# Order and form of the first two products of a long single-core kernel, and the engine that issues its stores

### What does this kernel compute?

```python
def hybrid_mixer(h, w_in, ...):
    proj = h @ w_in
    z, xbc, dt_raw, q, k, v, g, gk_lr, gate_ssd, gate_gla = _split_cols(proj, IN_SPLIT_SIZES)
    xbc = jax.nn.silu(causal_depthwise_conv(xbc, ssd_conv_w, ssd_conv_b))
    ...
    dt = jax.nn.softplus(dt_raw.astype(f32) + ssd_dt_bias.astype(f32))      # 64 columns
    ...
    gk = jax.nn.log_sigmoid((gk_lr @ gla_gk_w + gla_gk_b).astype(f32)) / GLA_GATE_NORMALIZER   # gk_lr: 16 columns
    ...
    merged = (jax.nn.sigmoid(gate_ssd + gate_bias[0]) * branch_ssd
              + jax.nn.sigmoid(gate_gla + gate_bias[1]) * branch_gla)
    return merged @ w_out
```

### What does the change do?

Four things change. The first block of the stream is now a 512-column block of `w_in`; the 80 columns are the second block, and in it the weight tile (80 columns) is the standing factor and the 256 tokens move, so that its result has the 80 columns on the partitions. It is copied by ScalarE, stored turned, and dt is turned back by two transposes from SBUF. x is turned by quarters: the first quarter ahead of the first piece, the others after pieces 0, 1 and 2. Ten products of zeros run on TensorE while the first loads are under way, and SyncE holds its third piece until the second quarter of x has landed. The stores of blocks are issued by GpSimd, as soon as both halves are copied, and no more by ScalarE.

```diff
@@ schedule
-    block(lambda q: w_dt(q) + w_gk(q), 0, KT, SSD_H + GLA_R, "dram", "shared", 0).before = [("start",)]
-    beside(into(COL_BC), "shared", at=0)
-    for j in range(1, 2 * SSD_G * SSD_N // BLK):
+    into(COL_BC).before = [("start",)]
+    block(lambda q: w_dt(q) + w_gk(q), 0, KT, SSD_H + GLA_R, "shared_in")
+    beside(into(COL_BC + BLK), "shared", at=0)
+    for j in range(2, 2 * SSD_G * SSD_N // BLK):
         into(COL_BC + j * BLK)
@@ tensor
+        def turn_input(n):
+            pe.wait_ge(*load[n]["x", n])
+            for t in range(NT):
+                k = 2 * n + t
+                if k >= 4:
+                    pe.wait_ge(*start.dve["lo", k - 4])
+                turn(4 + k % 4, xin[:, t, n * BLK:(n + 1) * BLK]).then_inc(*start.pe("turned", k))
+
         def at_start():
-            for n in range(NB):
-                pe.wait_ge(*load[n]["x", n])
-                for t in range(NT):
-                    k = 2 * n + t
-                    if k >= 4:
-                        pe.wait_ge(*start.dve["lo", k - 4])
-                    turn(4 + k % 4, xin[:, t, n * BLK:(n + 1) * BLK]).then_inc(*start.pe("turned", k))
-            pe.wait_ge(*start.dve["lo", 7])
+            pe.wait_ge(*start.dve["zeros"])
+            for _ in range(WARM):
+                pe.matmul(bank[7][:, 0:P], drained[:, 1, 0, 0:P], drained[:, 1, 0, 0:P], start=True, stop=True)
+            turn_input(0)
             yield
+        def shared_columns(b, q):
+
+            p = b.first + q
+            r = p % SPLIT_RING
+            pe.wait_ge(*split_lo[p])
+            o = bank[2 * b.half][0:b.n, 0:S]
+            for k in range(b.per):
+                xk = b.tile(q, k)
+                a, z_ = q == 0 and k == 0, q == b.pieces - 1 and k == b.per - 1
+                pe.matmul(o, w_lo[:, r, k, 0:b.n], x_hi[:, xk, :], start=a, stop=False)
+                pe.matmul(o, w_hi[:, r, k, 0:b.n], x_hi[:, xk, :], start=False, stop=False)
+                op = pe.matmul(o, w_hi[:, r, k, 0:b.n], x_lo[:, xk, :], start=False, stop=z_)
+            op.then_inc(*summed(p))
+
         def ssd_shared():
+            yield 5
+            pe.wait_ge(*drain_act[start_of["shared_in",].number])
+            for t in range(NT):
+                op = pe.transpose(bank[6][:, t * SSD_H:(t + 1) * SSD_H], drained[0:SSD_H, 1, 0, tokens(t)],
+                                  ident[0:SSD_H, 0:SSD_H])
+            op.then_inc(*shared.pe("dt"))
@@ tensor, stream
+            if b.number == 0 and q % 2 == 0:
+                pe.wait_ge(*start.dve["lo", q + 1])
...
+                if b.kind == "shared_in":
+                    shared_columns(b, q)
+                    beside.reach(p, b.every)
+                    continue
...
+                if b.number == 0 and q < NB - 1:
+                    turn_input(q + 1)
@@ scalar
             for k in range(8):
+                if k % 2 == 0:
+                    convert(k // 2)
                 act.wait_ge(*start.pe["turned", k])
                 high(4 + k % 4, 4 * (k // 2), k % 2).then_inc(*start.act("hi", k))
...
         def ssd_shared():
-            yield 6
-            act.wait_ge(*stored[0][0])
+            yield 2
             act.dma_start(tri, i["causal"]).then_inc(*load[0]("tri"))
-            act.dma_start(t_a, rows(dram["shared"])[:, :, 0:SSD_H]).then_inc(*load[0]("t_a"))
...
         def store(b):
 
-            if b.kind == "dram":
-                act.wait_ge(*drain_act[b.number])
-                act.wait_ge(*drain_dve[b.number])
-                to = rows(dram[b.info[0]])[:, :, b.info[1]:b.info[1] + b.n]
-                act.dma_start(to, drained[:, b.half, :, 0:b.n]).then_inc(*stored[b.half](b.number))
@@ vector
         def at_start():
+            dve.memset(drained[:, 1, 0, 0:P], 0.0).then_inc(*start.dve("zeros"))
             for k in range(8):
+                if k % 2 == 0:
+                    convert(k // 2)
                 dve.wait_ge(*start.act["hi", k])
                 lower(4 + k % 4, 4 * (k // 2), k % 2).then_inc(*start.dve("lo", k))
@@ gpsimd
+        def sends(some):
+
+            for b in some:
+                pool.wait_ge(*drain_act[b.number])
+                if b.kind == "shared_in":
+                    pool.dma_start(dram["shared"], drained[0:b.n, b.half, 0, 0:S]).then_inc(*stored[b.half](b.number))
+                    continue
+                pool.wait_ge(*drain_dve[b.number])
+                to = rows(dram[b.info[0]])[:, :, b.info[1]:b.info[1] + b.n]
+                pool.dma_start(to, drained[:, b.half, :, 0:b.n]).then_inc(*stored[b.half](b.number))
...
+        sent = [b for b in blocks if b.kind == "dram"]
+        sends([b for b in blocks if b.kind == "shared_in" or b.kind == "dram" and b.info[0] == "proj"])
+        for l in range(LAYERS):
+            sends([b for b in sent if b.info[0] in ("proj2", "latent") and b.info[-1] == l])
+            biases(l)
@@ sync
         for p, (b, q) in enumerate(places):
             slot = p % RAW_RING
+            if p == 2:
+                sp.wait_ge(*load[1]["x", 1])
```

More of the change, by code:

```diff
@@ L34 @@
 CONV_T = 6
+WARM = 10
 GLA_H, GLA_K, GLA_V, GLA_C, GLA_R = 4, 256, 512, 64, 16
@@ L412, in emit @@
         "proj": scratch("proj", [S, N_IN]),
-        "shared": scratch("shared", [S, SSD_H + GLA_R]),
+        "shared": scratch("shared", [SSD_H + GLA_R, S]),
         "proj2": scratch("proj2", [S, N_IN2]),
@@ L433, in emit @@
     stored = [tally(f"stored{n}", 16) for n in range(2)]
+    branch_out = [tally(f"branch{n}_out", 16) for n in range(2)]
     load = [tally(f"load{n}", 16) for n in range(4)]
@@ L456, in both_landed, with sent_off @@
     def both_landed(b):
-        return [stored[n][c.number] for n in range(2) for c in [last_store(b, n)] if c is not None]
+        return [sent_off(c) for n in range(2) for c in [last_store(b, n)] if c is not None]
+    def sent_off(c):
+        return (branch_out if c.kind == "ssd_branch" else stored)[c.half][c.number]
     def last_store(b, half):
-        done = [c for c in blocks[:b.number + 1] if c.half == half and c.kind in ("dram", "ssd_branch")]
+        done = [c for c in blocks[:b.number + 1] if c.half == half and c.kind in ("dram", "shared_in", "ssd_branch")]
         return done[-1] if done else None
@@ L468, in drained_by @@
     def drained_by(b):
+        if b.kind == "shared_in":
+            return drain_act[b.number]
         return drain_dve[b.number] if b.own is None else edge.dve["sum", b.own, b.info[1], NT - 1]
@@ L506, in emit @@
     room = Room()
-    low = room(NT, GLA_R)
     lowt = room(S)
@@ L690, in turned_lower @@
                     turn(7, halves[n % 2][:, t, :]).then_inc(*turned.pe("turned", m))
[L692 to L698, removed]
         def gla_head(h):
             yield GLA_STEP["gk"]
-            pe.wait_ge(*turned.dve["low"])
-            if h:
+            if h == 0:
+                pe.wait_ge(*load[2]["low"])
+                pe.wait_ge(*ssd.dve["out", SSD_G - 1])
+            else:
                 pe.wait_ge(*gla.act["cross", h - 1])
@@ L870, in tensor @@
         stages = {"start": at_start, "shared": ssd_shared, "ssd": ssd_group, "lower": turned_lower,
-                  "gla_begin": gla_begin, "gla": gla_head, "heads_o": turn_heads_o, "sum_begins": nothing,
+                  "gla_begin": nothing, "gla": gla_head, "heads_o": turn_heads_o, "sum_begins": nothing,
                   "edge": nothing, "skew": nothing, "latents": latents, "grouped": grouped,
@@ L1145, in gla_begin @@
             act.wait_ge(*side_out["heads_y", SSD_G - 1])
-            act.dma_start(low, rows(dram["shared"])[:, :, SSD_H:SSD_H + GLA_R]).then_inc(*load[2]("low"))
+            act.wait_ge(*turned.dve["ones"])
+            act.wait_ge(*stored[1][start_of["shared_in",].number])
+            act.dma_start(lowt[0:GLA_R, :], dram["shared"][SSD_H:SSD_H + GLA_R, :]).then_inc(*load[2]("low"))
             for to, name in ((tri64, "causal64"), (most, "most64"), (least, "least64")):
@@ L1498, in result @@
             before = store_before(b)
+            if b.kind == "shared_in":
+                act.wait_ge(*summed[b.last])
+                A(drained[0:b.n, b.half, 0, 0:S], bank[2 * b.half][0:b.n, 0:S], ACT.Copy).then_inc(
+                    *drain_act(b.number))
             if b.kind == "dram":
@@ L1501, in result @@
                 if before:
-                    act.wait_ge(*stored[b.half][before.number])
+                    act.wait_ge(*sent_off(before))
+                    if before.kind == "shared_in":
+                        act.wait_ge(*shared.pe["dt"])
                 A(drained[:, b.half, 0, 0:b.n], bank[2 * b.half][:, 0:b.n], ACT.Copy, **scaled(b)).then_inc(
@@ L1552, in store @@
                 act.dma_start(gated[:, :, h * BLK:(h + 1) * BLK], drained[:, b.half, :, :]).then_inc(
-                    *stored[b.half](b.number))
+                    *branch_out[b.half](b.number))
                 if h + 1 < NB:
@@ L1558, in stream @@
```

(26 more changed lines are left out.)

### Where does the old version spend its time?

One profiled execution on the slowest core, in us unless ns is written; L12 is line 12 of the kernel. 1 busy time (PEld: TensorE's weight loads), 2 busy tenths in 40 slices (PEclk: granted clock), 3 DMA queues, 4 the chain that ended last, 5 costly groups with the idle time before them and its releaser, 6 DMA issues.

```text
span 2985.7 us, 34798 instructions
## 1 busy us (share of the span) xinstructions
PE 2922.4 (98%) x13611; PEld 2421.1 (81%) x13611; DVE 1780.9 (60%) x2287; ACT 1466.3 (49%) x1997; POOL 21.6 (1%) x39
## 2 busy tenths in 40 slices
PE   8999999999999999999999999999899999899998
PEld 7888888888888788787888888888778877788886
DVE  4556666666655555566655555455666546666556
ACT  4456666665555554443443434333445544445544
POOL 0000000000000000000000000000000010000010
PEclk8999999999999999999999999999999999999999
DMA  6766666667776677865665665655566665666664
GB/s 211 220 214 224 229 221 224 230 228 240 250 237 212 218 227 246 300 220 154 221 214 174 204 189 186 196 179 181 180 220 206 222 202 204 201 223 207 212 212 159
DMA packets 338274, 634.20 MB, mean 212 GB/s; under 512 B 28333, under 2 KB 48045, under 8 KB 335806
## 3 DMA queue, kind: packets, MB, share of 16 engines
q1 hardware_dynamic: 268736, 506.13, 52.7%
q10 hardware_dynamic: 68190, 123.23, 11.9%
q0 software_dynamic: 1184, 2.62, 0.4%
HBM read 582.21 MB, written 49.69 MB: 212 GB/s over the span
## 4 chain that ended last, share of the span: by engine, by line
PE 91%; DVE 3%; DMA 3%; ACT 1%; issue 1%; ACTq 0%; DVEq 0%
PE bank L941 28%; PE bank L943 28%; PE bank L942 28%; PE bank L603 2%; PE bank L802 1%; DVE w_lo L1596 1%; PE bank L818 1%; PE bank L668 1%; DMA raw<-in_w_out 1%; ACT w_hi L971 1%; DMA arena<-in_sin 1%; PE bank L810 0%; PE bank L791 0%; PE bank L642 0%; DVE x_lo L1601 0%
## 5 line engine op out<-in xcount | busy, mean ns | idle before, releaser
L1596 DVE TENSOR_TENSOR w_lo<-raw,w_hi 128x1024 fp32r<-128x1024 f32 (+2 forms) x980 | 1158.4, 1206 | 722.4 <-ACT w_hi L971 711.0
L941 PE MATMUL bank<-w_lo,x_hi 128*128 128x512 f32 (+2 forms) x3920 | 1550.7, 396 | 22.9 <-DVE x_lo L1601 6.8
L943 PE MATMUL bank<-w_hi,x_lo 128*128 128x512 f32 (+2 forms) x3920 | 1528.3, 390 | 0.0
L942 PE MATMUL bank<-w_hi,x_hi 128*128 128x512 f32 (+2 forms) x3920 | 1528.0, 390 | 0.0
L971 ACT ACTIVATE w_hi<-raw 128x1024 fp32r<-128x1024 f32 (+2 forms) x980 | 993.1, 1044 | 714.4 <-PE bank L943 278.4
L941 PEld LDWEIGHTS bank<-w_lo,x_hi 128*128 128x128 f32 x3920 | 745.5, 190 | 177.7 <-DVE x_lo L1601 11.3
L943 PEld LDWEIGHTS bank<-w_hi,x_lo 128*128 128x128 f32 x3920 | 745.5, 190 | 151.8
L942 PEld LDWEIGHTS bank<-w_hi,x_hi 128*128 128x128 f32 x3920 | 746.2, 190 | 147.3 <-issue 2.9
L976 ACT ACTIVATE x_hi<-bank 128x512 fp32r<-128x512 f32 (+1 forms) x120 | 66.8, 589 | 327.3 <-PE bank L603 327.2
L1601 DVE TENSOR_TENSOR x_lo<-bank,x_hi 128x512 fp32r<-128x512 f32 (+1 forms) x120 | 78.2, 678 | 176.6 <-ACT x_hi L976 176.6
L603 PE MATMUL bank<-ident,arena 128*128 128x128 f32 x472 | 69.4, 286 | 29.5 <-DVE arena L1903 15.2
(11 more groups left out here) (197 smaller groups left out, 1191.8 us busy)
## 6 DMA issues: line engine op xcount, KB each, us to landing
raw<-in_w_in SPq DMA_DIRECT2D x496, 512.0 KB, 4.9
raw<-in_w_up SPq DMA_DIRECT2D x128, 512.0 KB, 4.3
raw<-in_w_down SPq DMA_DIRECT2D x128, 512.0 KB, 4.7
raw<-in_w_out SPq DMA_DIRECT2D x96, 512.0 KB, 4.7
raw<-in_w_ssd_branch SPq DMA_DIRECT2D x64, 512.0 KB, 5.5
proj<-stage ACTq DMA_DIRECT2D x60, 512.0 KB, 5.4
arena<-proj ACTq DMA_DIRECT2D x50, 512.0 KB, 4.9
raw<-in_w_gla_branch SPq DMA_DIRECT2D x32, 512.0 KB, 5.5
```

The lines of the kernel that those rows point to most:

```text
L941: pe.matmul(o, x_hi[:, xk, tokens(t)], w_lo[:, r, k, 0:b.n], start=a, stop=False)
L942: pe.matmul(o, x_hi[:, xk, tokens(t)], w_hi[:, r, k, 0:b.n], start=False, stop=False)
L943: op = pe.matmul(o, x_lo[:, xk, tokens(t)], w_hi[:, r, k, 0:b.n], start=False, stop=z_)
L1596: TT(w_lo[:, p % SPLIT_RING, 0:b.per, 0:b.n], raw[:, p % RAW_RING, 0:b.per, 0:b.n], w_hi[:, p % SPLIT_RING, 0:b.per, 0:b.n].bitcast(F32), ...
```

### What were the times without the change?

| what | before |
|---|---|
| median of 3 runs | 2986.47 us (2982.28 to 2990.97) |
| profiled execution: its own time, its span | 2987.2 us, 2985.7 us |
| PE busy | 2922.4 us, 98% |
| PEld busy (weight loads) | 2421.1 us, 81% |
| DVE busy | 1780.9 us, 60% |
| ACT busy | 1466.3 us, 49% |
| POOL busy | 21.6 us, 1% |
| chain that ended last | PE 91%; DVE 3%; DMA 3%; ACT 1%; issue 1% |
| DMA | 634.20 MB, mean 212 GB/s |

### What happened to the run time?

New time over old: 0.9963, so close to no change.

The kernel takes 2975.71 us (median, 2969.78 to 2983.63) against 2988.31 us for the kernel before, timed beside it (2979.82 to 2994.49). The ratio of the runs is 0.9963, interval 0.9956 to 0.9970, so the change saves about 11 us (9 to 13); the two medians are 12.6 us apart, which lies within that.

A forecast was written before the change was run, and what follows sets the result against it. TensorE's product stream was taken to bound the kernel (98% of the span). The first two blocks would end near 41 us instead of 58.1, 17 us less, minus 2 us for waits: 2971 us, range 2962 to 2980.

The forecast's parts named there:

- the 80-column products: First block before: 96 products, 20.5 us, 0.213 us each, paced by loading 128x128 factors; after, 48 products of 256 columns, 5.6 us.
- The end of the two blocks before: Start of the kernel before: seven wide products at 0.447 us, 89 at 0.231, ending at about 58.1 us.
- The start of the first product: Start of the changed kernel: x at 5.6 us, splits of 1.06 and 1.23 us, first product near 10 us.
- The clock at the start: First wide products after: they should hold the clock up; if it falls, seven slow products cost only 1.5 us.
- Waits for pieces: Start of the stream after: 2 us taken off the 17 us gain, as x and weights share the DMA early.
- The 24 transposes between pieces: First wide block after: turning x between pieces of weights adds about 3 us.
- The stores: Block stores through GpSimd leave two pieces earlier, and the chain shows no store: effect near zero.
- The forecast's strongest way to be slower: GpSimd's stores land late or slow VectorE's splits, 0.4 us for each of some 66: about 2997 us; slower 0.05.

### Why was the prediction right, and where its steps missed?

**The main cause.** The change saves about 11 us (9 to 13) of 2988.31 us, and the form of the 80-column products, with the weight tile standing and the tokens moving, makes most of it. With that form alone, the block still first and nothing else of the start changed, the kernel was at 0.9974 (0.9963 to 0.9985) of the time before, about 7.8 us less, and its third block started at 47.65 us instead of 57.77: 10.1 of the 12.7 us that the whole change gains there. With the new order alone, the products as before, the lead in the main stream was 1.9 us and the kernel as a whole was not faster (1.0015, 1.0005 to 1.0025). The block itself went from 20.48 us to 5.46 us.

**Why the form counts.** The forecast said that the 80-column products go at the pace of loading the 128x128 tiles of x, not of their 80 columns, and that with the weight tile standing 48 products take 5.6 us, each half the time of a wide one. It was 5.46 us. Two things were in the old price. There are twice as many products, each with a full 128-column load: even at the full clock they took 0.11 us each when the new order was tried with the old form, so all 96 would take 10.6 us, an estimate from that pace. And they ran at the low clock. The forecast noted the 0.50 beside them, 0.213 us each, but left open what caused it. Of the 15.0 us that the block lost, by that estimate about 10 us are the clock (20.48 to 10.6) and 5 us the number of products (10.6 to 5.46).

With the old form in the new order the clock was 1.00 when the 80-column block began, TensorE had no gap in it, and after 5.1 us the clock fell to 0.50 and stayed there for the rest of the block. So a wait ahead of the block is not needed for the fall. In the kernel before there was one, of 2.03 us, and the clock fell in it, at about 13.7 us; the old products then ran at 0.50 from the first to the last. In the new form the block ran at 1.00 throughout. It is hardly longer than the 5.1 us after which the old form lost the clock, but with the form alone it took 7.0 us, with 1.90 us of waiting ahead of it and 0.53 us within, and the clock was 1.00 there as well. Which trait of the old products costs the clock, their 80 moving columns or their 128-column loads, no run separates.

The Trainium skill's page "TensorE: Matmul & The Clock Gate", section "LDWEIGHTS (loading the stationary operand)", has the time of a load grow with the columns P of the tile, as P / 1.2 ns; for 128 columns that is 107 ns, an estimate by its formula. The trace agrees at the full clock, with 0.11 us a product; at the low one it was 0.213 us, and there the measurement decides.

**The end of the two blocks before.** Forecast 58.1 us, in the trace 57.77 us. Right.

**The start of the first product: missed by 1.6 us.** The forecast put it near 10 us, with x at 5.6 us as before. It was 11.61 us, as x came at 8.23 us. Before, x shared the DMA engines with four small pieces of 80 KB; after, with two of 512 KB. With the second piece held until x had landed, the transposes began at 6.81 us and the first product at 9.48 us (one execution).

**The clock at the start: mis-sized.** The forecast gave a low clock at most seven slow products and 1.5 us, and did not put them into its sum. It was low for 10.2 us, for twelve products and the transposes around them. The ten products of zeros ended at 4.98 us, TensorE stood still until 8.23 us, and the clock fell at 7.5 us, ahead of the first real product. With 25 products of zeros, which last until x is there, the clock did not fall and the third block started at 42.39 us; from the first product to there it took 2.8 us less (one execution). With no zeros at all the third block started at 44.49 us (one execution): the ten bring nothing.

The same page of the Trainium skill, section "HAM oscillation — how this bites in real kernels", tells of waits for a DMA between bursts of products that put the clock down again, so that the next burst starts slowly. The trace agrees, with 3.25 us of waiting for x and 0.43 us a product after it. The fall inside a block without any gap is a second case: the old products, placed behind the first wide block, lost the clock after 5.1 us.

**Waits for pieces: missed, by luck of sign.** 2 us were taken off for waits on pieces of weights. There was one, of 0.27 us. The 2 us stood in for the late x (1.6 us) and for part of the low clock (2.8 us, of which the sum held nothing), so the sum came close by luck: forecast about 43 us for the start of the third block, with the 2 us in, measured 45.08. The 24 transposes between pieces were put at 3 us and took 1.19 + 0.79 + 0.80 = 2.8 us.

**The stores.** Forecast near zero, and shown for the main stream: 861.07 us from the third block to the same products of the linear attention with GpSimd, 861.16 us with ScalarE. With the stores put back the kernel was at 0.9960 (0.9946 to 0.9974), with them by GpSimd at 0.9963. The forecast's strongest way to be slower, 0.4 us for each of some 66 stores, did not occur: GpSimd spends 0.73 us on each issue of a block's store, but in its own idle time, and VectorE's splits took 1206 ns on average in both. In the total the two intervals leave room for some us either way.

**From the start to the whole.** The lead of 12.7 us at 45 us was 12.5 us at 906 us and 9.4 us at the end of the profiled executions. It shrinks and grows at the edges between stages, where TensorE waits, and the clock falls for some us in some executions and not in others. In single executions it went either way from the third block to the end: from 10.1 to 10.1 us with the form alone, from 14.1 to 8.1 with the stores put back, from 15.4 to 21.5 with 25 products of zeros. The timed gain of about 11 us lies within that. So of the 15.5 us less that were forecast, 2.4 us are missing at the third block (15.1 forecast, 12.7 measured), and the rest, about 2 us, is no more than this scatter. The time of 2975.71 us against the 2971 forecast is inside the range. Form and order add up in the main stream (10.4 + 1.9 us against 12.5 at 906 us), but not in the whole kernel. What stays open is why the kernel with the order alone was 1.5 to 7.5 us slower than before, though it led by 1.9 us in the main stream.

### What carries over to other kernels?

When one side of a product is narrow, try letting it stand and the wide side move: here that made half as many products with smaller loads, the clock stayed up, and the same arithmetic took 5.46 us instead of 20.48. Keep TensorE busy up to the first real product or not at all: here products of zeros that ended 3.25 us before x was there gained nothing. And hold back the loads that the first product does not need (here 2.1 us of its start). Measure a lead at a fixed place of the stream, early and late, before a difference of a few us in the total is put down to a cause.

### What did the runs show of the hardware that was not expected?

- The granted clock fell to 0.50 in a stretch in which TensorE was 100% busy: 5.1 us into back-to-back products of 80 moving columns with 128x128 loads. It was 1.00 throughout 5.46 us of products of 256 moving columns with 80-column loads, and throughout 7.0 us of them with 0.53 us of waiting within.
- The length of a stretch at the low clock varies between executions of nearly the same start: nine or twelve slow products after the same ten products of zeros, 1.4 us at the third block, of which 0.5 us is x that came earlier.
- Two 512 KB loads on one queue put off a 512 KB load on another from 5.64 to 8.23 us, while 323 GB/s flowed from 4.98 to 7.50 us; with one of the two held it landed at 6.81 us.
- A store of 512 KB issued by GpSimd costs it 0.73 us, and the splits of ScalarE and VectorE did not get slower by it: 1044 and 1206 ns on average before and after.
